# Two-layer hybrid encoder: transposes of the identity, read by nobody, in the second DeltaNet chunk's inversion levels

**Profile.** The page is one execution under the profiler, slowest core; times in us unless marked ns, Lnnn a source line. Parts: engine busy times, 40 slices in busy tenths (PEclk is TensorE's granted clock), DMA queues, the critical chain, the costliest instruction groups (busy, mean ns, idle before and its releaser), DMA issues.

```text
span 2158.2 us, 31392 instructions
## 1 busy us (share of the span) xinstructions
PE 1990.2 (92%) x11108; PEld 1687.2 (78%) x11108; DVE 1573.1 (73%) x2259; ACT 1200.2 (56%) x1602; POOL 73.5 (3%) x67
## 2 busy tenths in 40 slices
PE   7998989899999969898899999999999989999897
PEld 6986867799999948687777787777877778777785
DVE  7658575555558585755688897887978879788796
ACT  4543323343344533222577677776777777767674
POOL 1001011000000011020000000000000000000000
PEclk9987879899999989898799999999999999999998
DMA  9400000645454200014499898998989989889893
GB/s 291 144 25 1 1 1 21 201 160 173 151 184 138 74 1 1 1 59 147 145 338 325 298 365 285 339 329 296 362 285 339 330 295 364 302 318 329 300 362 131
DMA packets 239427, 442.95 MB, mean 205 GB/s; under 512 B 14320, under 2 KB 94240, under 8 KB 239216
## 3 DMA queue, kind: packets, MB, share of 16 engines
q1 hardware_dynamic: 238320, 437.87, 58.0%
q0 software_dynamic: 1024, 3.93, 0.5%
HBM read 439.61 MB, written 2.16 MB: 205 GB/s over the span
## 4 chain that ended last, share of the span: by engine, by line
PE 79%; DVE 14%; issue 3%; ACT 3%; DMA 0%; DVEq 0%; ACTq 0%; POOL 0%; SPq 0%; POOLq 0%
PE ps L1740 20%; PE ps L1742 20%; PE ps L1741 19%; PE ps L2123 2%; PE ps L2108 2%; DVE w_lo L1626 2%; PE ps L2127 2%; DVE cacc L1142 2%; PE ps L1753 2%; ACT w_hi L952 2%; DVE w_lo L1046 1%; PE ps L1902 1%; PE ps L2253 1%; PE ps L2235 1%; DVE acc L1667 1%
## 5 line engine op out<-in xcount | busy, mean ns | idle before, releaser
L1626 DVE TENSOR_TENSOR w_lo<-raw,w_hi 128x1024 fp32r<-128x1024 f32 x672 | 807.8, 1223 | 141.5 <-ACT w_hi L952 130.8
L952 ACT ACTIVATE w_hi<-raw 128x1024 fp32r<-128x1024 f32 x672 | 703.6, 1059 | 190.7 <-PE ps L1742 189.6
L1740 PE MATMUL ps<-w_hi,xe_hi 128*128 128x512 f32 x896 | 367.8, 410 | 37.9 <-DVE w_lo L1626 37.9
L1742 PE MATMUL ps<-w_lo,xe_hi 128*128 128x512 f32 x896 | 359.5, 401 | 0.0
L1741 PE MATMUL ps<-w_hi,xe_lo 128*128 128x512 f32 x896 | 359.3, 401 | 0.0
L1046 DVE TENSOR_TENSOR w_lo<-raw,w_hi 128x1024 fp32r<-128x1024 f32 (+1 forms) x164 | 183.5, 1156 | 123.6 <-ACT w_hi L698 123.6
L1740 PE MATMUL ps<-u_hi,w_hi 128*128 128x272 f32 x800 | 238.2, 298 | 15.5 <-DVE u_lo L1096 11.8
L1740 PEld LDWEIGHTS ps<-w_hi,xe_hi 128*128 128x128 f32 x896 | 171.6, 191 | 86.2 <-DVE w_lo L1626 48.2
L1742 PE MATMUL ps<-u_lo,w_hi 128*128 128x272 f32 x800 | 234.2, 293 | 0.0
L1741 PE MATMUL ps<-u_hi,w_lo 128*128 128x272 f32 x800 | 233.2, 291 | 0.0
L698 ACT ACTIVATE w_hi<-raw 128x1024 fp32r<-128x1024 f32 (+1 forms) x164 | 159.6, 1001 | 124.2 <-PE ps L1742 124.2
(11 more groups left out here) (383 smaller groups left out, 2874.5 us busy)
## 6 DMA issues: line engine op xcount, KB each, us to landing
raw<-in_moe_w_gate SPq DMA_DIRECT2D x112, 1024.0 KB, 5.1
raw<-in_moe_w_up SPq DMA_DIRECT2D x112, 1024.0 KB, 5.1
raw<-in_moe_w_down SPq DMA_DIRECT2D x112, 1024.0 KB, 4.9
raw<-in_w_in SPq DMA_DIRECT2D x30, 1024.0 KB, 5.8
raw<-in_w_out SPq DMA_DIRECT2D x16, 768.0 KB, 5.4
raw<-in_ffn_w_gate SPq DMA_DIRECT2D x11, 1024.0 KB, 5.1
raw<-in_ffn_w_up SPq DMA_DIRECT2D x11, 1024.0 KB, 5.2
raw<-in_ffn_w_down SPq DMA_DIRECT2D x8, 896.0 KB, 4.9
```

The lines of the kernel that those rows point to most:

```text
L952: nc.scalar.activation(w_hi[(2 * NU + j) % SPLITS][:, :], raw[:, slot, PART * (j % 2):PART * (j % 2) + PART], ACT.Copy).then_inc(hi_ready, 1)
L1626: V.tensor_tensor(w_lo[(2 * NU + j) % SPLITS][:, :], raw[:, mslot(j // 2), PART * (j % 2):PART * (j % 2) + PART], w_hi[(2 * NU + j) % SPLI ...
L1740: mm(o, w[0], x[0], start=first, stop=False)
L1742: return mm(o, w[0], x[1], start=False, stop=last)
```

**Old kernel.**

| what | value |
|---|---|
| time, median of 3 runs | 2155.3 us (2154.8 to 2156.95) |
| profiled execution's own span | 2158.2 us |
| PE busy | 1990.2 us (92%) |
| VectorE (DVE) busy | 1573.1 us (73%) |
| ScalarE (ACT) busy | 1200.2 us (56%) |
| GpSimd (POOL) busy | 73.5 us (3%) |
| mean granted TensorE clock | 0.947 of full speed |
| chain that ended last | PE 79%, DVE 14%, issue 3%, ACT 3% |

**Reference program.**

```python
for l in range(DEPTH):
    u = rms_norm(h, attn_norm_w[l])
    ... = split_columns(u @ w_in[l])
    y_dn = gated_deltanet(...)      # both directions, 4 heads
    y_df = diff_attention(...)
    y_ml = mla_attention(...)
    h = h + concatenate([y_dn, y_df, y_ml], axis=-1) @ w_out[l]
    u = rms_norm(h, ffn_norm_w[l])
    h = h + (swiglu(u, ...) if l % 2 == 0 else moe_swiglu(u, ...))
```

```python
lhs = a_mat + eye
value = triangular_solve(lhs, v_beta, lower=True, unit_diagonal=True)
k_cumdecay = triangular_solve(lhs, k_beta * exp(gc), lower=True, unit_diagonal=True)
```

**Patch.** A helper issues `n` transposes of the identity into a PSUM bank. In the second chunk (`s` = 1) of each layer, at levels 2 to 6 and only in direction 0, it runs eight into bank 0 ahead of the wait for the mask and `T`, and eight into bank 1 ahead of the wait for `X`. Both banks are overwritten by the level's own products later; no engine reads the transposes and no semaphore counts them.

```diff
+            def dummies(bank, n):
+
+                for _ in range(n):
+                    nc.tensor.transpose(ps[:, bank, 0:P], ident, ident)
+
...
                             else:
+                                if d == 0 and s and n >= 2:
+                                    dummies(0, 8)
                                 dn_pool.wait(pe, l, "mask", s, n, d)
                                 dve_w("T", s, n - 1, d)
...
                         for d in range(2):
+                            if d == 0 and s and n >= 2:
+                                dummies(1, 8)
                             act_w("x", s, n, d)
```

**Estimate beforehand.** PE itself was taken to limit the second DeltaNet chunk: 19 x 0.88 + 1.76 = 18.5 us, less 1 to 2 us of hidden stalls, about 17 us more, giving 2172.3 us, range 2165 to 2177.

**Outcome.** Slower: a run takes 0.63% more time than it did.

| what | before | after |
|---|---|---|
| median of 5 runs each | 2156.39 us | 2169.8 us |
| ratio, 95% interval | 1 | 1.0063 [1.0048, 1.0078] |
| profiled execution's own span | 2158.2 us | 2167.0 us |
| PE busy | 1990.2 us | 1998.3 us |
| PE records | 11108 | 11268 |

What follows compares the result with a forecast made beforehand.

Steps and rivals of the forecast that it cites:

- PE limits the chunk, and transposes are added and not hidden: Second DeltaNet chunk, levels two to six, both layers: PE has no idle time, so 160 transposes add about 17 us.
- Eight transposes take 0.88 us at the higher clock: Each group of eight in the second chunk was priced at 0.88 us; 19 of 20 groups counted so.
- The first group of layer 0 falls at the lower clock, 1.76 us: Layer 0's first group in the second chunk was priced at 1.76 us, the only one at the lower clock.
- One to two microseconds of hidden stalls: Small hidden PE stalls in the second chunks would be filled, taking 1 to 2 us off the 18.5 us sum.
- The forecast's most for one place: Last levels of layer 1, first product to next: some 0.2 us of hidden stall to fill (2.07 against 1.89 us).
- The loss lies on the path to the end: Behind the second chunk, PE's waits and output projection follow its end, so a later end moves all that follows.
- The feared other side: Transposes fill hidden waits of about 0.9 us per place, layer 0's clock steadies: 2154 us; within 0.2% had chance 0.06.

**Why the prediction was right.**

The main cause: PE has no idle time in levels two to six of the second DeltaNet chunk (in the kernel before it is busy for 44.32 of 44.32 us in layer 0 and 30.15 of 30.15 us in layer 1), so 160 added transposes lengthen the two chunks by 8.28 us (layer 0) and 7.65 us (layer 1), 15.9 us in all, and nothing behind the chunks takes that up. The kernel took 2169.8 us against 2156.39 us, 13.6 us more by the ratio [10.4, 16.8]; 15.9 us lies within that.

- **PE limits the chunk, and transposes are added and not hidden.** Right. With the transposes in layer 1 alone, layer 1's stretch from level two to the first sum of squares behind the chunk took 49.62 us; with them in layer 0 alone it took 41.97 us, as before. Layer 0's stretch took 64.27 us with them in layer 0 alone and 55.98 us with them in layer 1 alone, both at granted clock 1.00. With sixteen instead of eight at each place the two stretches grew by another 8.74 and 8.73 us, and the kernel was 31.9 us [27.8, 36.0] slower than before.
- **Eight transposes take 0.88 us at the higher clock.** Right: with sixteen instead of eight at each place, the second eight took (8.74 + 8.73) / 20 = 0.87 us a group. The 0.88 us came from three transposes of attention probabilities in 0.33 us, slightly smaller ones (128*96 in the row, where the added ones have 128*128).
- **The first group of layer 0 falls at the lower clock, 1.76 us.** This term did not hold: in the changed kernel the clock was up by 304.91 us and that group took 0.93 us (310.90 to 311.83). The execution it was read from happened to rise late, at about 320 us. With transposes in layer 1 alone, so none in layer 0, the clock in layer 0 was up by 305.23 us too, and in the three other profiled executions it was up at the same row of the code. A clock level read from one execution is not a property of that place in the code. The Trainium skill, TensorE: Matmul & The Clock Gate, Part 1, says that the transition point varies from run to run, by 500 ns either way. The traces here agree that it varies, but by far more: about 305 against about 320 us.
- **One to two microseconds of hidden stalls.** Right: 8.74 + 8.73 = 17.5 us of work lengthened the stretches by 15.9 us, so 1.5 us were stalls. The forecast's most for one place, 0.2 us, was a little low: where no attention work is left, PE's first product went from 2.07 to 1.79 us until the next start, 0.28 us less. The 1.89 us with attention work behind it, against which the 0.2 us was counted, held some 0.1 us of stall itself (1.79 us after the change, at level two of layer 1).
- **The loss lies on the path to the end.** Right: from the first sum of squares to the output projection it was 10.08 us before and 10.08 us after in layer 1, with the same wait of 1.35 us for VectorE ahead of it, and from the projection to the end 1180.59 us before and 1180.06 us after. Twenty transposes per layer placed in PE's wait for VectorE ahead of the projection, instead of in the chunks, cost nothing (ratio 0.9987 [0.9974, 1.0000]).
- **The feared other side, stalls of 0.9 us hidden at each place and a steadier clock.** It did not come: the stalls were about 0.08 us a group on average, and levels two to six were at granted clock 1.00 without transposes as well, once the clock had risen.

The forecast was 17 us more, the measurement 13.6 us. Of the 3.4 us between them 0.8 us is the group priced at the lower clock (1.76 against 0.93 us); the rest lies within the interval of 10.4 to 16.8 us, and is less than what a late or early rise of the clock moves. It also hangs on which runs of the kernel before are taken: against the median of the 19 later ones, 2153.32 us, the changed kernel's 2169.8 us is 16.5 us more, close to the forecast and to the 15.9 us of the traces. What a late rise is worth: in the profiled execution before, layer 0 took 14.86 us from the first product of level one to that of level two against 9.27 us after, and the stretch from there to the first sum of squares 58.34 us against 55.98 us with unchanged code at the early rise: 5.59 + 2.36 = 7.95 us. This is why the two profiled spans differ by 8.8 us only, although the transposes added 15.9 us.

**What to carry to other kernels.**

Look for idle time on an engine's own timeline before giving it filler work. In this kernel 40 transposes were free where PE idled in a wait for VectorE, and 160 cost 15.9 of their 17.5 us where PE was back to back with its clock already at the higher level; all that follows moved with them. Stalls that the idle column hides show when the time from one group's start to the next is held against the same group elsewhere (2.07 against 1.79 us here). Compare a stage between two kernels only at the same granted clock: one late rise was worth 7.95 us here, half of what this change added.

**What had not been expected of the hardware.**

Transposes kept the clock up. With 20 of them in the 10.08 us between the sums and the projection, the granted clock of that stretch was 0.98 (layer 0) and 0.97 (layer 1), where the five runs without transposes there had 0.72 to 0.85 in their ten such stretches. The 20 were spaced 0.11 us from start to start (20 in 2.35 us, of which the last one's own record is 0.27 us), half of the 0.22 us that eight transposes in 1.76 us had at the lower clock (granted clock 0.50). The Trainium skill, TensorE: Matmul & The Clock Gate, Part 4, says of transposes that the full clock doesn't engage for them; the times it gives are for bf16, and these are float32. This trace doesn't agree: the clock stayed at its higher level through them and 2.4 us or more longer than in the other runs (a mean of 0.97 leaves 0.6 of the 10.08 us at half speed, a mean of 0.85 leaves 3.0 us). Whether this makes the whole kernel faster is not settled: the ratio of 0.9987 has an interval that reaches 1.0000, and the projection still began at the lower level (granted clock 0.50 in its first 2.5 us in layer 0).
